# Weight loads of a hybrid decoder layer read from a DRAM layout made for them

**Trace summary.** One profiled execution on the slowest core, in us unless ns is written; L12 is line 12 of the kernel. 1 busy time (PEld: TensorE's weight loads), 2 busy tenths in 40 slices (PEclk: granted clock), 3 DMA queues, 4 the chain that ended last, 5 costly groups with the idle time before them and its releaser, 6 DMA issues.

```text
span 2210.5 us, 34067 instructions; the slowest of 8 cores (2167.1 to 2210.5 us)
## 1 busy us (share of the span) xinstructions
PE 2125.6 (96%) x11302; PEld 1022.8 (46%) x11302; DVE 1024.6 (46%) x1833; ACT 610.2 (28%) x1069; POOL 494.5 (22%) x608
## 2 busy tenths in 40 slices
PE   2999999998999999997999999999999999999999
PEld 1444444443444444443555555444444544444444
DVE  0364544346544454453455454566434454454444
ACT  2601111124111101134777777322121211111111
POOL 2120211015221021132646456310001221010100
PEclk9999999999999999998999999999999999999999
DMA  9664554028674486278434434961301455052402
GB/s 189 142 74 51 78 75 56 3 57 199 131 92 47 44 102 127 44 174 74 52 46 50 51 45 54 130 74 18 74 24 35 107 92 65 6 72 38 58 39 105
DMA packets 245216, 165.52 MB, mean 75 GB/s; under 512 B 168368, under 2 KB 223792, under 8 KB 242864
## 3 DMA queue, kind: packets, MB, share of 16 engines
q0 software_dynamic: 140656, 127.95, 38.7%
q1 hardware_dynamic: 104384, 35.31, 8.4%
HBM read 207.92 MB, written 19.92 MB: 103 GB/s over the span
## 4 chain that ended last, share of the span: by engine, by line
PE 88%; DMA 4%; SPq 2%; issue 2%; POOL 1%; DVE 1%; ACT 1%; POOLq 0%; ACTq 0%; DVEq 0%
PE ps L1114 87%; SPq L2118 2%; DMA Dw<-ffn_gate_up 2%; DMA B<-C 1%; DMA B<-B 1%; POOL C L2047 1%; DMA A<-Dw 1%; DMA B<-Dw 0%; DVE B L1649 0%; SPq L2137 0%; POOL rstd L2042 0%; DVE A L1660 0%; PE ps L1163 0%; ACT C L1480 0%; DMA Dw<-ffn_w_up 0%
## 5 line engine op out<-in xcount | busy, mean ns | idle before, releaser
L1114 PE MATMUL ps<-B,Dw 128*128 128x512 bf16 (+3 forms) x6144 | 1314.5, 370 | 33.0 <-DVE Dw L1705 12.3
L1114 PEld LDWEIGHTS ps<-B,Dw 128*128 128x128 bf16 x6144 | 595.9, 98 | 679.0 <-issue 53.7
L1506 ACT ACTIVATE E<-ps 128x512 f32<-128x512 f32 (+1 forms) x264 | 152.7, 578 | 1113.0 <-PE ps L1114 1099.3
L1114 PE MATMUL ps<-Dw,E 128*128 128x512 bf16 x1960 | 443.2, 379 | 5.7 <-DVE A L1660 3.4
L1655 DVE TENSOR_TENSOR E<-ps,E 128x512 bf16<-128x512 f32 (+1 forms) x256 | 170.8, 667 | 584.4 <-PE ps L1114 568.8
L1660 DVE TENSOR_TENSOR A<-ps,A 128x512 f32<-128x512 f32 x552 | 372.3, 688 | 80.4 <-PE ps L1114 78.8
L1114 PEld LDWEIGHTS ps<-Dw,E 128*128 128x128 bf16 x1960 | 187.3, 98 | 245.4 <-issue 30.3
L1955 POOL DMA_DIRECT2D Dw<-ffn_w_gate x60 | 42.5, 708 | 414.2 <-PE ps L1114 414.2
L1114 PE MATMUL ps<-B,C 128*128 128x512 bf16 (+1 forms) x512 | 114.1, 366 | 0.9 <-DVE Dw L1853 0.9
L1686 DVE CAST Dw<-ps 128x480 bf16<-128x480 f32 (+2 forms) x88 | 47.4, 554 | 133.5 <-PE ps L1114 119.6
L2054 POOL TENSOR_TENSOR Dw<-Dw,E 128x512 bf16<-128x512 bf16 x64 | 74.0, 1156 | 71.2 <-ACT Dw L1535 70.8
(11 more groups left out here) (110 smaller groups left out, 1306.1 us busy)
## 6 DMA issues: line engine op xcount, KB each, us to landing
Dw<-w_in POOLq DMA_DIRECT2D x60, 256.0 KB, 9.0
Dw<-ffn_w_down POOLq DMA_DIRECT2D x58, 256.0 KB, 6.4
C<-w_ada POOLq DMA_DIRECT2D x26, 512.0 KB, 9.7
Dw<-ffn_w_gate POOLq DMA_DIRECT2D x48, 256.0 KB, 5.5
Dw<-ffn_w_up POOLq DMA_DIRECT2D x48, 256.0 KB, 5.9
out<-A SPq DMA_DIRECT2D x15, 512.0 KB, 2.6
A<-xh POOLq DMA_DIRECT2D x3, 2048.0 KB, 31.2
A<-xo POOLq DMA_DIRECT2D x3, 2048.0 KB, 11.2
```

Source lines behind the costliest of these rows:

```text
L1114: return pe.matmul(out, lhsT=lhsT, rhs=rhs, start=first, stop=final)
L1506: act.activation(out=sgb[b][:, 0:w], in_=pss[b][:, 0:w], func=AF.Silu).then_inc(S["silu"], 1)
```

**Starting point.**

| | us |
|---|---|
| median of 3 runs | 2204.35 |
| lowest, highest | 2201.93, 2207.89 |
| profiled execution, its own time | 2212.34 |
| its span on the slowest core (7) | 2210.5 |
| spans of the 8 cores | 2167.1 to 2210.5 |
| granted TensorE clock, mean of core 7 | 0.993 |

**Reference program.**

```python
x = x + 0.5 * gt1 * ((silu(h @ w_gate) * (h @ w_up)) @ w_down)      # w_gate, w_up: 1024 x 2816
proj = h @ w_in                                                     # 1024 x 9728: q | k | v | u | B | C | two gates
o = dilated_attention(rms(q), rms(k), v)                            # 3 groups x 4 heads of 128
y_conv = (B * conv3(C * u)) @ w_conv_branch
x = x + gt2 * ((sig(g_attn) * (o @ w_attn_branch) + sig(g_conv) * y_conv) @ w_out)
x = x + 0.5 * gt3 * (second SwiGLU)
```

**Change tried.** Only the layout of weights in DRAM and the source patterns of the loads change; the host writes the new layouts ahead of the launch. Order, waits, destinations and the number of loads stay.

```diff
+RING_COLS = np.concatenate([...])
-    wada_d = din("w_ada", [D, 7 * D])
+    wada2_d = din("w_ada2", [D, D])
+    stage_d = din("w_ada38", [128, 6, 4, 2048])
-    ffn_d = ((din("ffn1_w_gate", [D, DFF]), din("ffn1_w_up", [D, DFF]), ...
+    ffn_d = ((din("ffn1_w_gate", [128, KC * DFF]), din("ffn1_w_up", [128, KC * DFF]), ...
-    win_d = din("w_in", [D, INW])
+    ring_d = din("w_in_ring", [128, NHEAD + KC, 3, KC * 128])
+    win_d = din("w_in_gates", [D, INW - 7680])
...
                 elif kind == "blk2":
-                    pool.dma_start(out=blk2, in_=kp(wada_d[:, 0:D])).then_inc(DS[n], 16)
+                    pool.dma_start(out=blk2, in_=kp(wada2_d)).then_inc(DS[n], 16)
...
-                    pool.dma_start(out=stage[c4 % 2], in_=kp(wada_d[:, (j - 2) * D + c4 * 256:(j - 2) * D + (c4 + 1) * 256])).then_inc(DS[n], 16)
+                    pool.dma_start(out=stage[c4 % 2], in_=stage_d[:, j - 3, c4].rearrange("p (k n) -> p k n", k=KC)).then_inc(DS[n], 16)
...
-                    c = slice(u.j0 * 128, (u.j0 + u.nj) * 128)
-                    pool.dma_start(out=W[u.s][:, 2 * q:2 * q + 2, 0:u.nj * 128], in_=kp(w[q * 256:(q + 1) * 256, c])).then_inc(DS[n], 16)
+                    c, w_n = KC * u.j0 * 128, u.nj * 128
+                    pool.dma_start(out=W[u.s][:, 2 * q:2 * q + 2, 0:w_n],
+                                   in_=w[:, c + 2 * q * w_n:c + (2 * q + 2) * w_n].rearrange("p (k n) -> p k n", k=2)).then_inc(DS[n], 16)
...
-                    c0 = ring_cols[i][j]
-                    pool.dma_start(out=ring[i % 3][j], in_=win_v[:, :, c0:c0 + 128]).then_inc(DS[n], 16)
+                    pool.dma_start(out=ring[i % 3][j], in_=ring_d[:, i, j].rearrange("p (k n) -> p k n", k=KC)).then_inc(DS[n], 16)
...
-                    pool.dma_start(out=wg_all[:, int(b)], in_=kp(win_d[:, 7680 + 1024 * b:8704 + 1024 * b])).then_inc(DS[n], 16)
+                    pool.dma_start(out=wg_all[:, int(b)], in_=kp(win_d[:, 1024 * b:1024 * b + 1024])).then_inc(DS[n], 16)
...
+    tiled = lambda w, n: np.ascontiguousarray(w.reshape(KC, 128, -1, n).transpose(1, 2, 0, 3))
+    pieces = lambda w: np.concatenate([tiled(w[:, j0 * 128:(j0 + nj) * 128], nj * 128).reshape(128, -1) for j0, nj in PIECES], axis=1)
+        "w_ada38": tiled(wada[:, 3 * D:], 256).reshape(128, 6, 4, 2048),
+        "ffn1_w_gate": pieces(w_gu[0]), "ffn1_w_up": pieces(w_gu[1]), ...
+        "w_in_ring": np.ascontiguousarray(
+            w_in[:, RING_COLS].reshape(KC, 128, NHEAD + KC, 3, 128).transpose(1, 2, 3, 0, 4).reshape(128, NHEAD + KC, 3, -1)),
```

More of the change, by code:

```diff
@@ L32 @@
 NHEAD = len(HEADS)
+RING_COLS = np.concatenate([np.arange(c, c + 128) for cols in
+                            [(3072 + (g * 4 + h) * 128, (g * 4 + h) * 128, 1536 + (g * 4 + h) * 128) for g, h in HEADS] +
+                            [(4608 + fc * 128, 6656 + fc * 128, 5632 + fc * 128) for fc in range(KC)] for c in cols])
 class Geometry:
@@ L704, in build_nc @@
     bcol_d = din("bcol", [128, 9 * KC])
-    ffn_d = ((din("ffn1_w_gate", [D, DFF]), din("ffn1_w_up", [D, DFF]), din("ffn1_w_down", [DFF, D])),
-             (din("ffn2_w_gate", [D, DFF]), din("ffn2_w_up", [D, DFF]), din("ffn2_w_down", [DFF, D])))
-    win_d = din("w_in", [D, INW])
+    ffn_d = ((din("ffn1_w_gate", [128, KC * DFF]), din("ffn1_w_up", [128, KC * DFF]), din("ffn1_w_down", [DFF, D])),
+             (din("ffn2_w_gate", [128, KC * DFF]), din("ffn2_w_up", [128, KC * DFF]), din("ffn2_w_down", [DFF, D])))
+    ring_d = din("w_in_ring", [128, NHEAD + KC, 3, KC * 128])
+    win_d = din("w_in_gates", [D, INW - 7680])
     wab_d = din("w_attn_branch", [512, D])
@@ L849, in programs @@
                 for s in range(3)]
-        ring_cols = [(3072 + (g * 4 + h) * 128, (g * 4 + h) * 128, 1536 + (g * 4 + h) * 128) for g, h in HEADS]
-        ring_cols += [(4608 + fc * 128, 6656 + fc * 128, 5632 + fc * 128) for fc in range(KC)]
         oc = [A[:, 8192 + tb * 6144:8192 + (tb + 1) * 6144] for tb in range(4)]
@@ L1998, in gpsimd @@
                         pool.wait_ge(DS["h2h0"], 16)
-                        pool.dma_start(out=wg_all[:, 1, 0:4], in_=kp(win_d[0:512, 8704:9728])).then_inc(DS[n], 16)
+                        pool.dma_start(out=wg_all[:, 1, 0:4], in_=kp(win_d[0:512, 1024:2048])).then_inc(DS[n], 16)
                         continue
@@ L2212, in _host_inputs @@
         "w_ada01": np.ascontiguousarray(wada[:, 0:2 * D].reshape(KC, 128, 2, KC, 128).transpose(1, 3, 2, 0, 4).reshape(128, KC, -1)),
-        "w_ada": np.ascontiguousarray(wada[:, 2 * D:]),
+        "w_ada2": np.ascontiguousarray(wada[:, 2 * D:3 * D]),
+        "w_ada38": tiled(wada[:, 3 * D:], 256).reshape(128, 6, 4, 2048),
         "ffn1_gate_up0": np.ascontiguousarray(
@@ L2219, in _host_inputs @@
         "bcol": np.ascontiguousarray(sq("b_ada").reshape(9 * KC, 128).T),
-        "ffn1_w_gate": w_gu[0], "ffn1_w_up": w_gu[1], "ffn1_w_down": sq("ffn1_w_down"),
-        "ffn2_w_gate": sq("ffn2_w_gate"), "ffn2_w_up": sq("ffn2_w_up"), "ffn2_w_down": sq("ffn2_w_down"),
-        "w_in": sq("w_in"), "w_attn_branch": sq("w_attn_branch"), "w_conv_branch": sq("w_conv_branch"),
+        "ffn1_w_gate": pieces(w_gu[0]), "ffn1_w_up": pieces(w_gu[1]), "ffn1_w_down": sq("ffn1_w_down"),
+        "ffn2_w_gate": pieces(sq("ffn2_w_gate")), "ffn2_w_up": pieces(sq("ffn2_w_up")), "ffn2_w_down": sq("ffn2_w_down"),
+        "w_in_ring": np.ascontiguousarray(
+            w_in[:, RING_COLS].reshape(KC, 128, NHEAD + KC, 3, 128).transpose(1, 2, 3, 0, 4).reshape(128, NHEAD + KC, 3, -1)),
+        "w_in_gates": np.ascontiguousarray(w_in[:, 7680:]),
+        "w_attn_branch": sq("w_attn_branch"), "w_conv_branch": sq("w_conv_branch"),
         "w_out": sq("w_out"),
```

4 lines of the change are left out of this document (2 added, 2 removed).

**Forecast.** Late cores bound it: TensorE waits on transposes that meet ring loads. Core 7: 2210.5 - 12.25 - 2.7 - 3.6 = 2192.0, with 1.84 on top 2193.8; forecast 2193 us, range 2186 to 2203.

**After the run.** About level: a run takes 0.35% less time than it did.

The kernel before took 2206.14 us (median of 20 runs), the changed one 2199.06 us (20 runs); the ratio is 0.9965, with a 95% interval of 0.995 to 0.9979, so some 7 to 8 us less. Ratios leave out runs at a lower granted clock, counts of spans leave out every die where a core with a front part shows 0.985 or less (both come with any kernel), and medians are of all runs, so a median can lie far above what its ratio says. The thirteen runs of the changed kernel behind the ratio have a median of 2196.66 us; the sixteen fastest of the kernel before, 2197.39 to 2212.03 us, have 2205.37. The profiled execution fell much more, from 2212.34 to 2195.32 us.

What follows compares the result with a forecast made beforehand.

Steps and rivals of the forecast that it cites:

- Packets, issue, POOL: POOL's queue: 140,656 packets become 53,104; ring issue falls from 896 to near 570 ns; some 40 us less POOL, worth 0.
- The six ring loads: Ring groups 1 and 2 before head 0's v transposes: 26.4 us becomes 13.3, through at 1013.6, ahead of 1014.95.
- The long and the short stall: TensorE idle at head 1's first projection (12.25 us, core 7) and some 75 us earlier (3.58); both forecast to go.
- The step that missed: what remains once the stall is gone: Slowest core after the stalls: core 7 near 2192.0 us, core 1 at 2191.8; profiled execution 2193.8 us.
- rival 1: Transposes beside ring loads: 2 KB packets hold them up, 6.6 us more, 2211 us; 6%.
- Rival 2: Ring loads: new layout, partitions 240 KiB apart, is read no faster; 26.4 us and the stall stay, 2204 us; 9%.
- rival 3: Half of the stall stays, from late loads or unprofiled runs owing time to something else: 2199 us; 15%.
- Rival 4: Ring loads never the cause; VectorE and SyncE on core 7 late from something else: 2204 us; chance counted in Rival 2.
- The guess on neighbours: Cores 6 and 7, and 2 and 3, share a memory; 1 and 5 have a neighbour with the other plan.
- Gate, up and w_ada: These weight loads are issued a piece ahead; TensorE's waits name none above 1 us; gain counted as 0.

Runs made afterwards that it cites:

- six more loads in the old form: Kernel before plus six extra 256 KB loads in the old ring form, in pairs around ring groups 1 and 2: 2209.43 us, ratio 1.0034.
- the padded one: Changed kernel with ring rows padded, so a partition's eight runs of 512 B lie 768 B apart: 2193.96 us, ratio 0.9981.
- four loads at equal bytes: Changed kernel plus four 256 KB loads beside head 0's v transposes: 256 B packets 2197.05 us, ratio 1.0005; 2 KB packets 2223.53 us, ratio 1.0084.
- the kernel with six more loads: Changed kernel plus six extra 256 KB loads in the new layout, around ring groups 1 and 2: 2215.73 us, ratio 1.0067.

**Why the prediction was right, and where it was not.**

**Packets, issue, POOL.** 53,104 packets and 551 ns per ring issue are as worked out; POOL lost 46.8 us where 40 were said, and it was worth nothing.

**The six ring loads.** 13.3 us was scaled from the load of w_out; 13.9 were measured, with 10.8 us for the longest landing where 10 was the bound named. The margin ahead of the transposes was thinner still than the 1.35 us said: 1010.8 against 1011.6.

**The long and the short stall.** Both went, the long one from cores 7, 6 and 2, with the clock, the short one from cores 7 and 6. The short one came back in some kernels with the old ring (3.29 us on core 3 of the change without the ring; 2.54 and 3.59 us on cores 6 and 7 with six more loads in the old form) and in none with the new or the padded one; no run was made for it alone. The 4.70 us of the earlier trace rows were misread in one point: they run from the start of the first transpose to the end of SyncE's second, with a wait between them, and SyncE is busy for 3.0 of them. Core 7 now shows 4.7 us in the same place (1011.6 to 1015.1 + 1.2). The six cores stand within 10.2 us, where 5 was said, since core 2 fell to 2183.3, and core 5 rose by 6.0 us without any stall: this spread of single executions was taken as 3 us either way and is somewhat more. With 2195.32 us against 2193.8 the sum for the profiled execution was short by 1.5 us.

**The step that missed: what remains once the stall is gone.** The prediction read the 8 us between 2212.3 and 2204.35 as a shorter stall on a late core, and this fits the runs of the result, of which fourteen of sixteen had a core above 2197 us. It then took 2192.0 us, the slowest core of one profiled execution with its stalls taken off, for the slowest core of a usual run (2193.8 with the 1.84 between span and time). In the thirteen runs six cores with medians of 2188.8 to 2190.6 give a slowest core of 2194.8 us and a run of 2196.66, 2.9 us more. The forecast of 2193 is 0.8 below its own sum, and 2199.06, the median of all twenty, lies 2.4 above the thirteen. So the gain is 8.7 us between these medians (7.7 by the ratio) and not 11. Beside the experiments the kernel before had fewer late cores, and the changed kernel was not run there; that it gains as much there isn't shown. What makes single cores vary by some us without a stall isn't settled.

**The argument against rival 1.** It said that the transposes can wait for no more than the loads' own time, which shrinks, and gave the rival 6%. Where loads and transposes do meet, this doesn't hold. With four loads at equal bytes the new form gives the longer stall on every core, 2.73 to 5.38 us against 0.84 to 1.18, and there the large loads' own time grew too. With six more loads it does so on two cores (17.79 and 17.07 us, against at most 9.63), while on the other four the new form is the shorter. In the changed kernel itself the rival's sign is there on core 0: SyncE spends 9.0 us on one transpose, where 8.5 was the bound named, and the first lands in 14.7 us instead of 7.5. But cores 0 and 4 end first. On the six cores that count the rival's mechanism didn't decide, because the shorter loads are through before the transposes start, by 0.8 us on core 7. The Trainium skill (DMA: Bandwidth & Descriptors, section Queues, rings and completion order) has an engine serve a queue for a packet of several descriptors before it turns to the next; the pair with four loads agrees with it in direction (5.6 us to landing on core 7 beside small descriptors, 11.4 on core 3 beside large). In the kernel with six more loads, though, the transposes are slowest where the loads pass only 264 packets in 12 us, and what holds both there is open.

**Rival 2.** The layout is read faster, and a pitch of 512 KiB changes nothing (10.2 us at most, against 10.8). The Trainium skill (DMA: Bandwidth & Descriptors, section Latency and other measured facts) has 207 GB/s for plain copies at a pitch of 512 KiB, where 214 is the full rate, and half of it only at 4 MiB; this run agrees for 512 KiB. No run here has a larger pitch.

**Rivals 3 and 4.** The stall was gone wholly in the profile, so half of it did not stay there. The thirteen runs lie at 2196.66, between the forecast and rival 3's 2199; its second reason (the runs owe their time to something besides this stall) holds for the 2.9 us above. That the median of all twenty, 2199.06, meets rival 3 is chance. Rival 4 falls by the provoked stalls.

**The guess on neighbours** held as far as times go: the pairs lengthen each other's loads, with core 5's 15.0 us as the exception. That they share a memory no row shows. **Gate, up and w_ada** at 0: nothing contradicts it; the layout of the ring alone has the same central ratio (0.9963), but intervals this wide don't exclude some us of either sign.

**What to carry to other kernels.**

Before a gain is taken from a profiled stall, look in how many of the listed runs and cores a core is late: here it was nearly every run in one set and one span of twelve in others. And the slowest of six scattering cores sets a floor above a core's median. A load that ends before a transpose starts costs it nothing; where the two must run side by side, large descriptors may be the worse ones, so move the loads in time first. When a layout change makes a load shorter, try the same packet count with the pieces near each other: here that alone did it.

**What the runs showed of the hardware that was not expected.**

- A transpose by SyncE landed in 5.2 to 5.8 us beside POOL's loads in packets of 256 B and in 7.3 to 12.9 us beside the same bytes in packets of 2 KB. On cores 0 and 4, where it starts with six ring loads, it took 7.0 to 9.4 us beside small packets and 12.8 to 17.1 beside large ones. In the worst case its packets took 109 ns each over 35 us, against 50 ns on a core with the old form. Whether that is the turn of the queues, the neighbour, or the memory is open.
- Six casting loads in runs of 512 B, some 5 MB apart in a partition, took at most 8.0 to 12.3 us to land on cores whose neighbour had no such loads at that time (15.0 in one case), and 12.9 to 22.0 us where it had; with the runs 768 B apart, at most 11.7 us, and 15.6 with six more loads beside them.
- Beside the experiments, 36 of 423 spans of the kernel before exceeded 2196 us, all 36 on cores whose neighbour has the same plan.
